# A decoder block with a retrieval layer on one core: VectorE takes each unit's front stages one unit later than TensorE and ScalarE

**Profiler page.** How to read it: one execution, slowest core, us unless ns; L and a number is a source line. 1 busy time by engine, 2 the same in 40 slices (tenths; PEclk the granted TensorE clock), 3 DMA queues, 4 the chain that set the end, 5 groups by cost and what they waited for, 6 DMA issues and landing times.

```text
span 3594.4 us, 27569 instructions
## 1 busy us (share of the span) xinstructions
PE 2225.6 (62%) x8762; PEld 982.4 (27%) x8762; DVE 1991.6 (55%) x4736; ACT 351.2 (10%) x756; POOL 1954.5 (54%) x2064
## 2 busy tenths in 40 slices
PE   7998777956676687555676687555433333333354
PEld 4545534433232232222332332232100000000011
DVE  2213787665687864454587764454788644444300
ACT  1211122110101210000011210000001000000000
POOL 0001222236556565566656665567777777777775
PEclk9999987987788798767788898876655655555678
DMA  4244765779999999999999999999999999999998
GB/s 164 94 144 170 288 230 200 270 300 407 395 386 397 359 405 405 408 407 409 393 382 405 357 405 405 408 407 410 409 405 404 405 407 405 410 407 409 407 410 347
DMA packets 390047, 1279.01 MB, mean 356 GB/s; under 512 B 35280, under 2 KB 40400, under 8 KB 389904
## 3 DMA queue, kind: packets, MB, share of 16 engines
q0 software_dynamic: 295376, 1075.19, 75.9%
q1 hardware_dynamic: 88912, 181.61, 13.9%
q10 hardware_dynamic: 5616, 20.45, 1.4%
HBM read 1264.53 MB, written 12.58 MB: 355 GB/s over the span
## 4 chain that ended last, share of the span: by engine, by line
PE 31%; DMA 30%; POOL 15%; DVE 14%; issue 8%; ACT 1%; DVEq 0%; POOLq 0%; ACTq 0%; SPq 0%
DMA rows<-in_peer_v,indexT 23%; PE work L520 16%; POOL rows L506 15%; PE vsum L721 9%; DMA rows<-in_peer_u,index_of 7%; DVE rows L1275 5%; PE work L685 3%; PE work L514 1%; DVE arena L950 1%; DVE top_i L948 0%; DVE top_i L954 0%; DVE arena L1088 0%; ACT arena L759 0%; PE work L697 0%; DVE pick_i L948 0%
## 5 line engine op out<-in xcount | busy, mean ns | idle before, releaser
L1275 DVE CUSTOM_DVE_ANT_0 rows<-rows,hn_now 128x1024 f32<-128x1024 f32 x1024 | 1225.0, 1219 | 818.7 <-DMA rows<-in_peer_u,index_of 789.0
L506 POOL DMA_INDIRECT rows<-in_peer_u,index_of x1024 | 972.3, 950 | 1291.4 <-PE vsum L721 409.1
L721 PE MATMUL vsum<-rows,zcoef 128*32 128x512 f32 x4096 | 774.1, 894 | 1035.9 <-DMA rows<-in_peer_v,indexT 1034.4
L506 POOL DMA_INDIRECT rows<-in_peer_v,indexT x1024 | 976.0, 953 | 327.7 <-issue 292.0
L520 PE MATMUL work<-arena 128*128 128x512 f32 (+1 forms) x2176 | 964.4, 600 | 47.4 <-DVEq L1072 18.3
L721 PEld LDWEIGHTS vsum<-rows,zcoef 128*32 128x32 f32 x4096 | 153.9, 141 | 1557.1 <-issue 1552.2
L520 PEld LDWEIGHTS work<-arena 128*128 128x128 f32 x2176 | 419.2, 197 | 580.6 <-issue 549.5
L759 ACT ACTIVATE arena<-work 128x512 f32<-128x512 f32 (+1 forms) x256 | 150.3, 587 | 1469.6 <-PE work L520 515.6
L685 PE MATMUL work<-arena 128*128 128x256 f32 x1024 | 245.8, 401 | 9.7 <-issue 8.9
L685 PEld LDWEIGHTS work<-arena 128*128 128x128 f32 x1024 | 205.3, 204 | 66.9 <-issue 36.4
L514 PE MATMUL work<-const,arena 128*128 128x128 f32 x488 | 89.8, 346 | 204.0 <-DVE arena L1097 64.3
(11 more groups left out here) (137 smaller groups left out, 1207.2 us busy)
## 6 DMA issues: line engine op xcount, KB each, us to landing
arena<-in_w_in SPq DMA_DIRECT2D x44, 2048.0 KB, 13.0
arena<-in_peer_w_query SPq DMA_DIRECT2D x16, 2048.0 KB, 19.7
arena<-in_w_ret_branch SPq DMA_DIRECT2D x8, 2048.0 KB, 15.2
arena<-in_w_out SPq DMA_DIRECT2D x8, 2048.0 KB, 16.0
rows<-in_peer_u,index_of POOLq DMA_INDIRECT x1024, 9.0
rows<-in_peer_v,indexT POOLq DMA_INDIRECT x1024, 9.2
arena<-in_x SPq DMA_DIRECT2D x16, 512.0 KB, 19.7
arena<-in_w_att_branch SPq DMA_DIRECT2D x4, 2048.0 KB, 12.0
```

The source lines that it names most:

```text
L506: pool.indirect_dma_start(rows[:, n % RING], None, table, bass.IndirectOffsetOnAxis(ap=places, axis=0),).then_inc(row_landed[n % RING], 16)
L721: last = pe.matmul(vsum[half][32 * j:32 * j + 32, :], zcoef[:, j, i % 8], rows[:, n % RING, half * CW:(half + 1) * CW], start=(i == 0), st ...
L1275: dve.tensor_tensor_reduce(out=rows[:, n % RING], in0=rows[:, n % RING], in1=hn_now[:], scale=1.0, scalar=0.0, op0=ALU.mult, op1=ALU.add, ...
```

**Timings so far.**

- time, median of 3 runs: 3597.71 us (3597.24 to 3598.02)
- the profiled execution: 3596.75 us, span 3594.4 us
- PE busy: 2225.6 us (62%)
- DVE busy: 1991.6 us (55%)
- POOL busy: 1954.5 us (54%)
- ACT busy: 351.2 us (10%)
- moved by DMA: 1279.01 MB, of it 1075.19 MB by the software queue of the gathers
- granted TensorE clock, mean: 0.77

**Computes.**

```python
def peer_ffn(hn, w_query, sub_keys_1, sub_keys_2, expert_u, expert_v):
    q = (hf @ w_query).reshape(T, PEER_HEADS, 2, PEER_HALF)
    s1 = jnp.einsum('thc,kc->thk', q[:, :, 0], sub_keys_1)
    s2 = jnp.einsum('thc,kc->thk', q[:, :, 1], sub_keys_2)
    v1, i1 = lax.top_k(s1, PEER_TOPK)
    v2, i2 = lax.top_k(s2, PEER_TOPK)
    ...
    top_score, pick = lax.top_k(cand_score, PEER_TOPK)
    expert_index = jnp.take_along_axis(cand_index, pick, axis=-1)
    gate = jax.nn.softmax(top_score, axis=-1)
    ...
        u = expert_u[ib]
        a = jnp.einsum('td,thkd->thk', xb, u)
        coef = gb * jax.nn.gelu(a, approximate=False)
        vv = expert_v[ib]
        return jnp.einsum('thk,thkd->td', coef, vv)

def reference(...):
    h = h + hybrid_mixer(rms_norm(h, norm_mix[layer]), positions, ...)
    h = h + peer_ffn(rms_norm(h, norm_ffn[layer]), ...)
    return rms_norm(h, norm_final)
```

**Modification.** VectorE walks another list than the two other engines. In it every front stage that stands behind a u unit in `PROGRAM` is held back until the next u unit's four dot products have been issued. The fronts of group 0 that stand ahead of the first u unit keep their places, and so do all other items (`coef`, `place`, `sum`, `scale`) among the u units. TensorE, ScalarE, GpSimd and the DMA queues keep their lists, and no instruction is added or taken away.

```diff
+def for_vector():
+    out, held, seen = [], [], 0
+    for item in PROGRAM:
+        if item[0] == "u":
+            out.append(item)
+            out += held
+            held, seen = [], seen + 1
+        elif item[0] == "front" and seen:
+            held.append(item)
+        else:
+            out.append(item)
+    return out + held
...
-            for kind, a, b in PROGRAM:
+            for kind, a, b in for_vector():
                 if kind == "front":
                     front(a, b)
```

**After the run.** New time over old: 1.0533, so slower.

The changed kernel takes 3788.26 us (median; 3784.78 to 3791.16), the kernel before 3597.47 us beside it: the ratio is 1.0533, with a 95% interval of 1.0515 to 1.0551. It is slower by 191 us, far above the range of the prediction.

A forecast was written before the change was run, and what follows sets the result against it. Gathers were taken to bound the kernel from about 810 us on. Twelve waits of 4.9 us (59 us), half absorbed by the ring, gave +30 us, the other terms about cancelling: 3628 us, range 3592 to 3668 us.

The forecast's parts named there:

- The twelve waits: TensorE waiting for VectorE's part of the same front stage, six stages each in groups 2 and 3: 12 x 4.9 = 59 us.
- all others, which I put at nothing net: Banks that VectorE empties later add a little; its vanished waits for TensorE take about as much back.
- Which stretch: Harm where fronts of groups 2 and 3 run; about zero in group 1's stretch before v begins (5 us gained, 5 lost).
- The direction of the harm: TensorE waits for VectorE's part ahead of the next v unit, so landed v rows keep their ring buffers; +30 us.
- The price of one wait: The next u unit's four dots ahead of VectorE's part, 4 x 1.22 = 4.9 us; their rows may not have landed.
- The number of waits: Six same-stage hand-overs from VectorE to TensorE in each of groups 2 and 3, twelve in all.
- Half absorbed by the ring: Of the 59 us of TensorE's waits in groups 2 and 3, the ring takes half, leaving +30 us.
- What would come back: Hiding VectorE's waits for TensorE returns at most about 41 us, the gather dips' cost against 407 GB/s; such waits are short.

**Why the prediction was wrong.**

The change put VectorE's part of every front stage behind the dot products of the next u unit, while TensorE and ScalarE kept their places. The forecast was 3628 us (3592 to 3668), a slower kernel by 30 us; measured were 3788.26 us, slower by 191 us.

**The main cause.** TensorE runs its list in order: fronts of a unit, then a v unit. When a front needs something of VectorE, TensorE now waits there for a whole u unit more, and the v unit's landed rows keep their buffers of the ring of 13, so that GpSimd can't issue the next gathers. GpSimd's waits for v matmuls rose from 422.1 to 632.4 us, its waits for late indexes in that stretch are 0.6 us, and the GB/s of the two stretches in which the mixers of groups 2 and 3 run fell from 357 or more to as low as 266. What shows the cause is a kernel with the same changed VectorE order in which TensorE too takes its fronts one v unit later: 3587.44 us, 0.26% less than before. VectorE's lag is harmless by itself; its lag against TensorE costs.

**The sum, step by step.** In the two stretches TensorE's waits for the other engines grew by 236 us. The twelve waits that I priced at 59 us grew by 106 us; all others, which I put at nothing net, grew by 130 us. Of the 236 us, 194 us became time, where I took half.

**Which stretch: right.** The forecast put the harm where the fronts of groups 2 and 3 run beside v units, and zero into the stretch before the first v unit. Measured against 407 GB/s the two dips grew from 20 to 115 us and from 20 to 119 us; the first v matmul came at 826 us instead of 832 us.

**The direction of the harm: right.** The chain of scaled keys on VectorE, transposes and v matmuls on TensorE, and gathers issued by GpSimd was named from the trace of before, and it is the one that grew. In one and the same stage TensorE's wait went from 11.09 to 22.18 us and GpSimd's from 6.74 to 16.73 us.

**The price of one wait: too small by nearly half.** I took the four dots, 4.9 us, and named the landing of their rows without putting a number on it. The twelve waits grew by 8.8 us each in the mean. The gathers bound this stretch, so VectorE often doesn't find the next u unit's rows there: ahead of the scaled keys of group 2's first tile it sat idle 5.17 us for them, and TensorE's wait grew by 11.1 us, landing plus dots. With only one dot ahead of the held stages the kernel still took 3700.28 us, 54% of the loss; dots alone would have left about 25%. The rows for this were at hand: the period of a u and a v unit, estimated as eight gathers of 524,288 bytes at 407 GB/s, is 10.3 us.

**The number of waits: wrong by about half, and the costliest step.** I counted six stages a group in which TensorE needs VectorE's part of the same stage (norm's factor, probabilities, scaled keys, for two tiles), and said that PSUM banks that VectorE empties late add a little and that vanished waits take it back. With these six left in place 3684.91 us were measured, 54% of the loss back; with them alone held, 3673.72 us, 40% of the loss. When the scores of attention and the scores and sums of retention were left in place as well, the time fell to 3640.4 us, another 45 us. In group 2's stretch TensorE's waits outside the six stages went from 12 to 74 us: for banks of the scores, the masked scores of retention, the last index and smaller ones. Four PSUM banks are shared by all fronts, and a stage's result is often used one or two stages on, so a hand-over can lie between stages as well as in one.

**Half absorbed by the ring: wrong.** In group 2's stretch TensorE's waits grew by 116 us and the dip by 95 us, in group 3's by 120 and 99 us: some 80% became time. The ring had little slack left, as I read it: GpSimd already waited for v matmuls 264 us between 800 and 2100 us before the change.

**What would come back: not seen.** I gave the vanished waits of VectorE for TensorE about as much as the banks, and put at about 41 us (the rows give 40) what hiding them could return at most. They are small (the longest had been about 5 us), and in the changed kernel the dips only grew. The gains that were measured are 0.26% with TensorE a unit later too and 0.16% (3589.8 us) with almost only the last group's retrieval stages held, where no mixer stage runs beside them; the cause of either is not shown.

The Trainium skill, in "TensorE: Matmul & The Clock Gate", Part 3, "The mechanism", says that matmuls start and end strictly in program order. The trace agrees: in the kernel after, TensorE waits 22.18 us for the scaled keys of group 2's first tile, no v matmul passes the four transposes that need them, and the next one starts right behind them, at 1228.07 us. In "Perfetto Trace Analysis", "Optimization Strategy", the Trainium skill says that gaps repeating on the engine that should be saturated can mean too few buffers. The dips to 266 GB/s are such gaps, but here the cause was an order: with the same 13 buffers and TensorE's list moved as well they were gone.

What stays open: which stages, of the mixers or of the retrieval, hold the last 45 us; what the retrieval's lag costs beside the mixers, as no run had it alone; and why holding the six stages alone (76 us) and holding nearly all but them (87 us) add to 163 us instead of 191. A lag of two units was not tried. By the order of the gathers it can't end: a v unit, a u unit, a v unit and a u unit are 16 gathers in a ring of 13, so the second u unit would need buffers that only the blocked v unit can free.

**What to carry to other kernels.**

When in-order engines share a list and hand results to one another, moving one engine's part changes the distance to all the others: look up who waits for its results or for its reads of PSUM, and what else of value (here landed rows in a ring) stands behind the waiting engine. Price such a wait by the whole period of what was put ahead (here 10.3 us by estimate, 8.8 us measured), landing of its data included, and not by its busy time (4.9 us). To let a whole chain lag, move producer and consumer together. A stage can be put off by itself where nobody soon waits for it; here the last group's retrieval stages could. And count, in the lists themselves, which stages an edit really moves.

**What the runs showed of the hardware.**

GpSimd issues a gather every 1.24 us (0.94 us and 0.30 us to the next, as in the issues from 1231.99 us on), and at 407 GB/s a gather's 524,288 bytes take 1.29 us. The two are so near that a hole in the issues is hardly made up for: after a wait of 16.73 us GpSimd issues only some 4% faster than the DMA engines drain, and in every kernel here most slices without a mixer stage, once v units run, are at 405 to 410 GB/s and none is above 410. I had expected the ring to smooth half of the waits.
